# Partial sums of squares on GpSimd in front of the norm's matmuls with ones

## The diff under test

GpSimd adds the squares of feature chunks 0 to 5 as they are made, five additions one after the other, into a new f32 tile `sqsum`; the last one writes its sum as bf16 over the square of chunk 5. The step "tnst" takes three matmuls in place of eight: that sum and the squares of chunks 6 and 7. It holds for every later norm but the last half part of the final one.

```diff
+    sqsum = nc.alloc_sbuf_tensor("sqsum", [128, 512], F32)
...
+    def summed(norm, part):
+
+        return norm != (0, 0) and part != (2, 256, 256)
...
                 norm, part, bk = a
                 t, c0, w = NPART(part)
                 take(bk)
-                for kc in range(8):
-                    pe.wait_ge(*sq_ready(*norm, part, kc))
-                    ins = mm(ps[:, bk, 0:w], onesb[:], SQ[norm + (part, kc)], start=kc == 0, stop=kc == 7)
+                if summed(norm, part):
+                    pe.wait_ge(NSA, norm + (part, 5))
+                    for kc in (5, 6, 7):
+                        if kc > 5:
+                            pe.wait_ge(*sq_ready(*norm, part, kc))
+                        ins = mm(ps[:, bk, 0:w], onesb[:], SQ[norm + (part, kc)], start=kc == 5, stop=kc == 7)
+                else:
+                    for kc in range(8):
+                        pe.wait_ge(*sq_ready(*norm, part, kc))
+                        ins = mm(ps[:, bk, 0:w], onesb[:], SQ[norm + (part, kc)], start=kc == 0, stop=kc == 7)
                 ins.then_inc(NST.of(norm + (part,)), 1)
                 back[bk] = (NLN, norm + (part,))
...
+            elif kind == "tnsq":
+                norm, part, kc, u = a
+                if summed(norm, part) and 0 < kc < 6:
+                    w = NPART(part)[2]
+                    sq = [SQ[norm + (part, k)] for k in range(8)]
+                    pool.wait_ge(NSQA, norm + (part, kc))
+                    if kc > 1:
+                        pool.wait_ge(NSA, norm + (part, kc - 1))
+                    elif sum_before:
+                        pool.wait_ge(NSA, sum_before)
+                    sum_before = norm + (part, kc)
+                    tt(sq[5] if kc == 5 else sqsum[:, 0:w], sq[0] if kc == 1 else sqsum[:, 0:w], sq[kc], ALU.add).then_inc(NSA.of(sum_before), 1)
```

More of the change, by code:

```diff
@@ L665, in program @@
     RTA, RTD = sig("rtab_act"), sig("rtab_dve")
-    NSQA, NSQD, NSQP, NST = sig("sq_act"), sig("sq_dve"), sig("sq_pool"), sig("norm_sum")
+    NSQA, NSQD, NSQP, NSA, NST = sig("sq_act"), sig("sq_dve"), sig("sq_pool"), sig("sq_added"), sig("norm_sum")
     NLN, NRS, NXD, NXP, NMA, NMD, NXF = (sig(n) for n in ("norm_ln", "norm_rs", "norm_x_dve", "norm_x_pool", "norm_h_act", "norm_h_dve", "final_x"))
@@ L1653, in tt @@
             return nc.gpsimd.tensor_tensor(out=out, in0=in0, in1=in1, op=op)
+        sum_before = None
         for st in steps:
```

## What the kernel has to compute

```python
def rms_norm(x, g):
    x32 = x.astype(jnp.float32)
    y = x32 * lax.rsqrt(jnp.mean(x32 * x32, axis=-1, keepdims=True) + EPS)
    return (y * g.astype(jnp.float32)).astype(x.dtype)

for i in range(DEPTH):
    hp = modulate(rms_norm(xp, norm_g[i, 0]), mc[0], mc[1])
    hs = modulate(rms_norm(xs, norm_g[i, 0]), ms[0], ms[1])
    ...                                  # attention or retention, gated residual add
    hp = modulate(rms_norm(xp, norm_g[i, 1]), mc[3], mc[4])
    hs = modulate(rms_norm(xs, norm_g[i, 1]), ms[3], ms[4])
    ...                                  # MLP, gated residual add
y_prompt = rms_norm(xp, final_norm_g)
y_sample = rms_norm(xs, final_norm_g)
```

## Baseline

| What | Before |
|---|---|
| median of 3 runs | 1311.13 us |
| the profiled execution's own time | 1311.96 us |
| its span, slowest core (core 2) | 1310.8 us |
| TensorE busy, matmuls | 1220.1 us (93%) |
| VectorE busy | 730.6 us (56%) |
| ScalarE busy | 544.7 us (42%) |
| GpSimd busy | 154.2 us (12%) |
| TensorE in the chain that ended last | 83% of the span |

### Profiler output for the unedited kernel

How to read it: one execution, slowest core, us unless ns; L and a number is a source line. 1 busy time by engine, 2 the same in 40 slices (tenths; PEclk the granted TensorE clock), 3 DMA queues, 4 the chain that set the end, 5 groups by cost and what they waited for, 6 DMA issues and landing times.

```text
span 1310.8 us, 22042 instructions; the slowest of 8 cores (1306.6 to 1310.8 us)
## 1 busy us (share of the span) xinstructions
PE 1220.1 (93%) x7570; PEld 639.5 (49%) x7570; DVE 730.6 (56%) x1257; ACT 544.7 (42%) x829; POOL 154.2 (12%) x248
## 2 busy tenths in 40 slices
PE   1678899899999999999999999999999999999997
PEld 0234466654444444444456666666444444444445
DVE  3266333346566567655575546464665566655647
ACT  1467888846412211122564545454562211122133
POOL 3145100000000000000003232323000000000000
PEclk8789999999999999999999999999999999999999
DMA  9951733400664335555110413223236232231104
GB/s 176 224 101 33 121 74 66 81 18 14 150 117 78 66 65 94 100 97 97 33 33 16 98 36 79 50 64 74 58 65 111 54 62 52 45 65 33 33 8 186
DMA packets 20700, 99.20 MB, mean 76 GB/s; under 512 B 3184, under 2 KB 6256, under 8 KB 10992
## 3 DMA queue, kind: packets, MB, share of 16 engines
q0 software_dynamic: 11696, 75.01, 32.4%
q1 hardware_dynamic: 8896, 22.77, 5.2%
HBM read 161.24 MB, written 11.53 MB: 132 GB/s over the span
## 4 chain that ended last, share of the span: by engine, by line
PE 83%; DVE 5%; DMA 4%; ACT 4%; issue 3%; POOL 0%; DVEq 0%; ACTq 0%; SPq 0%; POOLq 0%
PE ps L958 26%; PE ps L970 19%; PE ps L938 11%; PE ps L984 6%; PE ps L901 4%; PE ps L878 3%; DMA xT<-xin 3%; PE ps L998 2%; PE ps L1010 2%; DMA wsl<-wqkv 2%; PE ps L829 2%; ACT arena L1103 1%; PE ps L948 1%; DVE arena L1342 1%; DVE xT L1350 1%
## 5 line engine op out<-in xcount | busy, mean ns | idle before, releaser
L1103 ACT ACTIVATE arena<-ps 128x512 f32<-128x512 f32 (+1 forms) x328 | 248.9, 772 | 477.3 <-PE ps L958 433.3
L958 PE MATMUL ps<-hT,wsl 128*128 128x512 bf16 x1536 | 337.7, 379 | 0.0
L1350 DVE SCALAR_TENSOR_TENSOR xT<-ps,modT,xT 128x512 f32<-128x512 f32 (+1 forms) x392 | 284.8, 738 | 94.4 <-PE ps L938 64.1
L970 PE MATMUL ps<-arena,wsl 128*128 128x512 bf16 x1152 | 256.7, 378 | 0.0
L1342 DVE TENSOR_TENSOR arena<-arena 128x512 bf16<-128x512 f32 x192 | 131.9, 691 | 198.8 <-ACT arena L1103 198.8
L958 PEld LDWEIGHTS ps<-hT,wsl 128*128 128x128 bf16 x1536 | 148.4, 98 | 178.3
L970 PEld LDWEIGHTS ps<-arena,wsl 128*128 128x128 bf16 x1152 | 106.5, 97 | 127.0
L938 PE MATMUL ps<-arena,wsl 128*128 128x512 bf16 (+1 forms) x640 | 127.5, 358 | 0.0
L784 PE MATMUL ps<-scT,wsl 128*128 128x2 bf16 x640 | 104.3, 165 | 0.0
L938 PEld LDWEIGHTS ps<-arena,wsl 128*128 128x128 bf16 x640 | 62.4, 98 | 60.5 <-issue 0.5
L984 PE MATMUL ps<-hT,wsl 128*128 128x512 bf16 x384 | 89.2, 379 | 1.3 <-DVE tmr L1342 1.3
(11 more groups left out here) (124 smaller groups left out, 1133.0 us busy)
## 6 DMA issues: line engine op xcount, KB each, us to landing
wsl<-w POOLq DMA_DIRECT2D x32, 1024.0 KB, 8.1
wsl<-w_mod POOLq DMA_DIRECT2D x24, 1024.0 KB, 11.0
wsl<-wr POOLq DMA_DIRECT2D x8, 1024.0 KB, 8.2
xT<-xin SPq DMA_DIRECT2D x3, 2048.0 KB, 19.7
yT<-xT SPq DMA_DIRECT2D x8, 512.0 KB, 3.0
wsl<-wqkv POOLq DMA_DIRECT2D x3, 1024.0 KB, 25.0
ns<-rsr SPq DMA_DIRECT2D x11, 256.0 KB, 5.2
wsl<-wo POOLq DMA_DIRECT2D x2, 1024.0 KB, 8.5
```

The lines of the kernel that those rows point to most:

```text
L958: ins = mm(ps[:, bk, :], w8(("w1", l, g))[:, kc, oc * 128:(oc + 1) * 128], hT[:, kc, tsl(t)], start=kc == 0, stop=kc == 7)
L970: ins = mm(ps[:, bk, :], w4(("w2", l, g))[:, kc, oc * 128:(oc + 1) * 128], h1[:, G["units", l, g, t], kc, :], start=kc == 0, stop=kc == 3)
L1103: return nc.scalar.activation(out=out, in_=in_, func=func, **kw)
L1350: return nc.vector.scalar_tensor_tensor(out=out, in0=in0, scalar=scalar, in1=in1, op0=op0, op1=op1)
```

## Timing with the edit

New time over old: 0.994, so faster.

The changed kernel took 1303.37 us (median of 4 runs, 1302.82 to 1303.79) against 1311.13 us for the kernel before, run beside it. The ratio is 0.994 with a 95% interval of 0.9928 to 0.9952, a gain of 7.8 us.

A forecast was written before the change was run, and what follows sets the result against it. The prediction took TensorE to set the pace from the output projection onward: 12.6 to 13.8 us of matmuls saved, less 1 to 3 us of new waits, with GpSimd's additions beside the path, gave 1300 us, range 1296 to 1307 us.

The forecast's parts named there:

- What the matmuls save: In the 12 changed sums: 55 full matmuls at 0.22 to 0.24 us and 5 half ones, 12.6 to 13.8 us saved.
- The additions run beside the path: 60 additions on GpSimd, 1.2 to 1.5 us each, keep up with squares coming every 1.75 us.
- What TensorE is spared comes off the end: From the output projection onward TensorE sets the pace, so its saving of 12.6 to 13.8 us shortens the kernel.
- The small waits, 1 to 3 us: New waits at the last projection, the half-width part and the retention take 1 to 3 us off the saving.
- GpSimd's small operations queueing behind additions: In the retention, small GpSimd operations wait behind the additions; part of the 1 to 3 us of new waits.

## Looking back

### Why the prediction was right in its direction and too high in its gain

The forecast was 1300 us, 11 us less; measured were 1303.37 us, 7.8 us less and inside the forecast range of 1296 to 1307. The forecast's own terms, 12.6 to 13.8 us spared less 1 to 3 us of new waits, give 1298 to 1301.5 us: the measured time lies inside the range only because that was set wider than the terms.

A sum below is the row of matmuls with ones that adds up the squares for one part of a norm. Twelve change: eleven full ones of 512 columns, and that of the first half part, 256 columns, of the final norm.

**The main cause of the gain is the one forecast: TensorE sets the pace, and a full sum with three matmuls holds it for 0.65 us instead of 1.73.** Core 7 of the kernel before, at the end of the retention, a sum and the matmuls behind it:

```profile
929.10 1.89 PE L948 MATMUL ps<-hT,onesb 128*128 128x512 bf16 x8
...
930.83 3.62 PE L938 MATMUL ps<-arena,wsl 128*128 128x512 bf16 x16
```

and of the changed kernel:

```profile
922.55 0.81 PE L956 MATMUL ps<-hT,onesb 128*128 128x512 bf16 x3
...
923.20 3.62 PE L943 MATMUL ps<-arena,wsl 128*128 128x512 bf16 x16
```

With three matmuls and no additions at all (the first five squares left out) the kernel took 1303.22 us, as the changed one did; with all the additions and eight matmuls it took 1.0008 times the time of before (0.9998 to 1.0019). From the first changed sum to the end, median of eight cores, the account is as follows (negative is faster; the kernel before takes 1016.30 us there):

| Item | us |
|---|---|
| eleven full sums, 5 matmuls x 0.216 us = 1.08 us each | -11.88 |
| five half-width matmuls of 0.108 us | -0.54 |
| given back in the retention: what is left over in the account, 1.08 and 0.94 of it at two sums | +2.18 |
| wait of 0.40 us in the sum of the final norm's second part | +0.40 |
| first half part: its 0.54 us not kept | +0.54 |
| first half part: later sum, then the lower clock | +1.74 |
| sum, and as measured (1008.74 - 1016.30) | -7.56 |

The remaining 0.16 us in the retention are shifts of a tenth or two at other waits there; the kernel without additions has them as well.

**What the matmuls save: slightly too high.** The forecast took 0.22 to 0.24 us for a matmul, 12.6 to 13.8 us in all; start to start it is 1.73/8 = 0.216 us, and the sum 12.42 us. The upper figure came from a group's busy time, 5.7 us over 24, which counts the last matmul of each sum to its own end, 1.89 us from the start, though the next one starts after 1.73.

**The additions run beside the path: right, but for the end.** The forecast was 1.2 to 1.5 us each, from two groups of GpSimd operations of this width with 1.19 and 1.40 us; only the second of them are additions, the first are products. At full width the new ones took 1.15 to 1.66 us, 1.27 on average. With the additions alone, all sums left at eight matmuls, TensorE came to the first half part's sum 0.25 us later than before. Nor did they hold up the weight loads that GpSimd issues: TensorE waited for none after 270 us, with the additions or without.

**What TensorE is spared comes off the end: wrong at two sums, and this is nearly half of what was lost.** The third part's sum before the retention and the first part's sum after it lie where TensorE soon waits for others. Core 7 of the kernel before, in order of time, at the first place:

```profile
668.24 1.23 DVE L1342 TENSOR_TENSOR rsr<-ps,arena 128x1024 f32<-128x1024 f32 x1 [2.65 <-PE ps L984]
...
672.10 1.29 DVE L1342 TENSOR_TENSOR tmr<-xT,rsr 128x512 f32<-128x512 f32 x2
...
677.31 1.91 PE L998 MATMUL ps<-wsl,hT 128*128 128x256 bf16 x16
```

and of the changed kernel:

```profile
661.59 1.23 DVE L1354 TENSOR_TENSOR rsr<-ps,arena 128x1024 f32<-128x1024 f32 x1 [1.38 <-PE ps L996]
...
665.45 1.29 DVE L1354 TENSOR_TENSOR tmr<-xT,rsr 128x512 f32<-128x512 f32 x2
...
670.66 1.58 PE L1010 MATMUL ps<-wsl,hT 128*128 128x256 bf16 x13 [1.21 <-ACT arena L1115]
```

VectorE starts its rotations when the projection ahead of the sum ends, and its normalisation 3.86 us later in both kernels (672.10 - 668.24 and 665.45 - 661.59). ScalarE's modulation follows, and the eviction that TensorE needs comes behind that in ScalarE's order. Five matmuls less on TensorE only make its wait 1.08 us longer. At the end of the retention it is ScalarE's own chain. Before:

```profile
931.07 1.28 ACT L1103 ACT_TABLE_LOAD   x1 [0.16 <-PE ps L948]
...
934.83 0.38 PE L1094 MATMUL ps<-identb,arena 128*128 128x128 bf16 x4 [0.39 <-ACT arena L1103]
```

and after:

```profile
924.38 1.28 ACT L1115 ACT_TABLE_LOAD   x1
...
928.14 0.38 PE L1106 MATMUL ps<-identb,arena 128*128 128x128 bf16 x4 [1.32 <-ACT arena L1115]
```

ScalarE squares, loads a table, does Ln and Exp and then the retention's normalisation, for which TensorE's transposes wait. Before, it waited only 0.16 us for the sum; after, the sum is ready when ScalarE comes to it. TensorE waits 1.32 us instead of 0.39, and 0.94 of 1.08 us is gone. The proof is the kernel in which these two sums went back to eight matmuls, and that of the first half part too: from the first sum to the end it took 1007.01 us, and 1007.00 us with the half part's alone put back and the two kept short.

**The small waits, 1 to 3 us: the places were right, the size and one mechanism wrong.** They came to 4.86 us (2.18 + 0.40 + 0.54 + 1.74). At the retention the forecast blamed GpSimd's small operations queueing behind additions; that cost nothing that can be seen, since without any addition the same time was lost there. Where additions run, GpSimd and VectorE do slow each other. Groups of VectorE over the whole span after (busy us, mean ns, idle us):

```profile
L1362 DVE SCALAR_TENSOR_TENSOR xT<-ps,modT,xT 128x512 f32<-128x512 f32 x376 | 277.0, 748 | 79.5 <-PE ps L943 49.3 <-PE ps L982 11.6 <-DVE xT L1362 0.9
L1354 DVE TENSOR_TENSOR tmr<-xT,rsr 128x512 f32<-128x512 f32 x72 | 50.4, 738 | 1.3 <-ACT rsr L1115 1.2
...
L1362 DVE SCALAR_TENSOR_TENSOR xT<-xT,cst_sb,rsr 128x512 f32<-128x512 f32 x16 | 12.4, 814 | 0.1
L1359 DVE TENSOR_SCALAR hT<-tmr,gsT,modT 128x512 bf16<-128x512 f32 x15 | 11.9, 790 | 1.8 <-DVE tmr L1354 0.5
```

Before, their means were 749, 683, 745 and 546 ns. The three groups that read SBUF alone became slower, up to 45% (790/546); the first, which reads PSUM too, did not. GpSimd's additions of full width, in turn, took between 1.15 and 1.66 us. The Trainium skill names this in "GPSIMD Engine Reference", section "8. Key points": GpSimd shares its SBUF interfaces with VectorE, and contends with operations of two SBUF inputs or in a two-port mode; the second and third group have two SBUF inputs and agree, and in which mode the fourth ran no run here shows. The contention cost the 0.40 us in the sum of the final norm's second part, which the kernel without additions does not show, and it made the squares of the first half part late; ahead of the final norm it cost next to nothing. Beside the kernel with three matmuls and no additions, the changed kernel was 0.77 us slower from the first sum to the end (1008.74 against 1007.97).

**What the forecast lacked altogether: the clock.** With the first half part's sum put back to eight matmuls, and its additions taken out, the time from the first sum to the end fell from 1008.74 to 1007.00 us. In the changed kernel that sum ends 0.51 us later than with eight matmuls, because VectorE's products beside the additions took longer and ScalarE's squares came later. From its end to the next sum it takes some 6.7 us instead of 5.2, at a granted clock that is 0.50 for a while; the last sum's own wait is then some 0.3 us shorter. On core 7 TensorE had been idle for 2.31 us and had done three matmuls when the clock went to 0.50. Either half of the change was enough for the fall: with three matmuls and no additions it came in the same way, behind idle pieces of 0.76 and 1.45 us, and with all the additions and eight matmuls it came as well, behind idle pieces of 0.41, 1.47 and 0.23 us. Before, and with the half part put back, TensorE stood idle there once, for 1.45 us, and the clock stayed. What exactly the clock goes by is not shown.

### What to carry to other kernels

Matmuls taken out of a stage that TensorE bounds come off the end one for one, but count only those behind which TensorE does not soon wait for VectorE or ScalarE: before spending work on a sum, look in the trace at whether the engine that needs its result was itself waiting for it. Matmuls that run inside a wait cost nothing. Where TensorE has to wait near the end, look at the granted clock behind the wait as well: taking matmuls out of it, or making its inputs later, can cost more in the matmuls that follow than the ones taken out were worth (1.74 us against 0.54 here). Work put on GpSimd slowed some of VectorE's operations on SBUF here, which matters only where VectorE is close to the path.

### What the runs showed of the hardware that was not expected

After two small idle pieces of TensorE, 0.76 and 1.45 us with one matmul between them, the granted clock went from 1.00 to 0.50 in all eight cores; so it did after one of 2.31 us, and after three of 0.41, 1.47 and 0.23 us between single matmuls. After one piece of 1.45 us behind six matmuls it did not, in any core of three kernels. The 48 half-width matmuls behind the sum took 6.75 to 7.07 us where it fell and 5.40 where it did not. GpSimd's additions with f32 sums took 0.67 to 1.16 us at 256 columns and 1.15 to 1.66 us at 512: beside a busy VectorE the half width is far from half the price. An addition of 256 columns that started 0.1 us ahead of a product of VectorE took 0.71 us, and the product 1.16 instead of 0.74; one that started 0.1 us behind a product took 1.13 us, and the product 0.74. And from one fixed point in the program to the end, two kernels agreed to 0.01 us in the median of eight cores (1007.00 and 1007.01 us), when their medians of whole runs were 1.0 us apart.
